# Gate and V of a GLA head in one set of 512-column matmuls, the gate multiplied in ahead of the turn

### Which function is being tuned?

```python
h = rms_norm(x, pre_norm_w) * (1 + scale) + shift
q, k, v, g, gate_lr, z, xbc, dt_raw = split(h @ w_in)
q = q * DK ** -0.5
log_a = log_sigmoid(gate_lr @ gla_gate_w2 + gla_gate_b) / 16
b = cumsum(log_a)                        # within a chunk
att = tril((q * exp(b)) @ (k * exp(-b)).T)
o = att @ v + (q * exp(b)) @ S           # S: state, 128 x 256
S = S * exp(b_last) + (k * exp(b_last - b)).T @ v
o = rms_norm(o, gla_norm_w) * silu(g)
...                                      # Mamba-2 group: y
mixed = concatenate([o, y]) @ w_out
x = x + gate * rms_norm(mixed, post_norm_w)
```

### What does the change do?

G and V of a head share one block of weights, `w_t`, four units wide. From step 1 on, each of the four token tiles is multiplied with all four units at once: 96 matmuls of 512 columns a step, G in the first 256 columns of the bank and V in the other 256, both with tokens on the partitions. ScalarE empties such a bank with two copies of 256 columns. SiLU of step n - 1 is taken at slot 0 of step n. VectorE multiplies O by its root and by SiLU(G) in one instruction ahead of the turn; behind the turn ScalarE multiplies by the norm's weight and writes y. Units 2 to 5 can be overwritten only when the last unit of a head is done, so their splitting moves to the end of the head's last step and to slots 0, 1 and 2 of the next step. The step 0 and the tail are rewritten to match; step 0 keeps 256 columns a matmul.

```diff
-    UQ, UK, UG, UV = 0, 1, 2, 4
+    UQ, UK, UT = 0, 1, 2
-    W_SLOTS = tuple(2 * u + 3 for u in range(UV))
-    V_SLOTS = (1, 3)
+    W_SLOTS = (3, 5, 3 * TB - 1)
+    T_SLOTS = (0, 1, 2)
-        w_v = w[:, UV:U].rearrange(...)
+        w_t = w[:, UT:U].rearrange(...)
-        gz = sb("gz", [P, 2, 2, B1])
+        gz = sb("gz", [P, 2, TB, DV])
...
 sync, main():
+                    if s == 0 and n > 0:
+                        load_w(h, 4)
+                        load_w(h, 5)
...
-                            for u in ((2,), (3, 4), (5,), ())[q]:
+                            for u in ((), (2,), (3,), ())[q]:
                                 load_w(h + 1, u)
...
 scalar, w_high(h, u):
-                wait(act, unit_done, (h * NB - 1) * U + (u + 1 if u < UV else U))
+                wait(act, unit_done, (h * NB - 1) * U + (u + 1 if u < UT else U))
...
 scalar, evacuate(n, u), from step 1 on:
+                    t = u - UT
+                    wait(act, gated_ready, (n - 1) * TB)
+                    act.activation(gz[:, n % 2, t, :], ps[:, PROJ + u % 2, 0:DV], ACT.Copy)
+                    wait(act, kv_done, (n - 1) * TB + t + 1)
+                    act.activation(v[:, t, :], ps[:, PROJ + u % 2, DV:2 * DV], ACT.Copy).then_inc(unit_out, 1)
...
-            def normed(r, t):
+            def square(r, t):
...
                 act.activation(squares[:, :], ps[:, O, 0:DV], ACT.Square, scale=1.0 / 16.0,
                                accum_out=ms[:, :]).then_inc(ms_ready, 1)
-                act.wait_ge(rstd_ready, m + 1)
-                wait(act, ot_done, m)
-                act.activation(o_n[:, :], ps[:, O, 0:DV], ACT.Copy, scale=rstd[:, :]).then_inc(on_ready, 1)
+            def weighted(r, t):
+                m = r * TB + t
+                act.wait_ge(ot_done, m + 1)
...
+                if t == 0:
+                    wait(act, y_stored, r * 48)
+                for f in range(2):
+                    last = act.activation(y[:, t, f, :], o_turned[:, f * P:(f + 1) * P], ACT.Copy,
+                                          scale=norm_col[:, f:f + 1])
+                last.then_inc(y_ready, 1)
...
 scalar, step(n):
+                    if n > 0 and i == 0:
+                        silu_gate(n - 1)
                     if n > 0 and i % 3 == 1:
-                        normed(n - 1, i // 3)
+                        square(n - 1, i // 3)
+                    if n > 0 and i % 3 == 2:
+                        weighted(n - 1, i // 3)
...
-                    if i == 7:
-                        silu_gate(n)
...
 vector:
             def gated(r, t):
                 m = r * TB + t
-                dve.wait_ge(ot_done, m + 1)
...
-                for f in range(2):
-                    last = dve.scalar_tensor_tensor(
-                        out=y[:, t, f, :], in0=o_turned[:, f * P:(f + 1) * P], scalar=norm_col[:, f:f + 1],
-                        in1=gz[:, r % 2, f, t * P:(t + 1) * P], op0=ALU.mult, op1=ALU.mult)
-                last.then_inc(y_ready, 1)
-                if t == TB - 1:
-                    difference(r * TB + TB)
+                dve.wait_ge(rstd_ready, m + 1)
+                wait(dve, ot_done, m)
+                dve.scalar_tensor_tensor(out=o_n[:, :], in0=ps[:, O, 0:DV], scalar=rstd[:, :], in1=gz[:, r % 2, t, :],
+                                         op0=ALU.mult, op1=ALU.mult).then_inc(gated_ready, 1)
...
 vector, step(n), behind the slots:
+                if n > 0:
+                    difference(n * TB)
...
 tensor, half_unit(n, u, half), from step 1 on:
-                    t = (u - UV) * 2 + half
-                    for k in range(KT):
-                        for i, (a, b) in enumerate(PASSES):
-                            mm = pe.matmul(ps[:, PROJ + u % 2, half * DV:(half + 1) * DV],
-                                           hl[:, par, k, a, t * P:(t + 1) * P], w_v[:, k, b, :],
+                    t = u - UT
+                    for k in range(half * KT // 2, (half + 1) * KT // 2):
+                        for i, (a, b) in enumerate(PASSES):
+                            mm = pe.matmul(ps[:, PROJ + u % 2, :], hl[:, par, k, a, t * P:(t + 1) * P], w_t[:, k, b, :],
                                            start=(k == 0 and i == 0), stop=(k == KT - 1 and i == 2))
...
 tensor, turn(r, t):
-                pe.wait_ge(on_ready, m + 1)
+                pe.wait_ge(gated_ready, m + 1)
...
 scalar, tail:
-            for u in range(UV, U):
-                w_high(GH, u)
+            silu_gate(STEPS - 1)
+            w_high(GH, 3)
+            w_high(GH, 4)
```

More of the change, by code:

```diff
@@ L199, in front @@
         code = sb("code", [P, T], F32R)
-        w_v = w[:, UV:U].rearrange("p u k c n -> p (u k c n)").rearrange("p (k c n) -> p k c n", k=KT, c=2)
+        w_t = w[:, UT:U].rearrange("p u k c n -> p (u k c n)").rearrange("p (k c n) -> p k c n", k=KT, c=2)
         w2 = sb("w2", [P, GH * DK], F32R)
@@ L298, in front @@
         ms_ready = sem("f_ms_ready"); mse_ready = sem("f_mse_ready"); rstd_ready = sem("f_rstd_ready")
-        att_cleared = sem("f_att_cleared"); odd_on_ready = sem("f_odd_on_ready")
-        on_ready = sem("f_on_ready"); ot_done = sem("f_ot_done"); y_ready = sem("f_y_ready"); diff_ready = sem("f_diff_ready"); y_stored = sem("f_y_stored")
+        att_cleared = sem("f_att_cleared")
+        gated_ready = sem("f_gated_ready"); ot_done = sem("f_ot_done"); y_ready = sem("f_y_ready"); diff_ready = sem("f_diff_ready"); y_stored = sem("f_y_stored")
         def part(u, p):
-            return w[:, u, :, p, :] if u < UV else w_v[:, :, p, (u - UV) * P:(u - UV + 1) * P]
+            return w[:, u, :, p, :] if u < UT else w_t[:, :, p, (u - UT) * P:(u - UT + 1) * P]
         def column(h, u):
@@ L422, in main @@
                         sp.dma_start(post_row, post_norm_w[0:1, :]).then_inc(rows_loaded, 16)
+                for u in (4, 5):
+                    load_w(GH, u)
             if part == 0:
@@ L486, in rstd_of @@
                 pool.wait_ge(mse_ready, m + 1)
-                wait(pool, on_ready, m)
+                wait(pool, gated_ready, m)
                 pool.tensor_tensor(rstd[:, :], mse[:, :], neg_half[:, 0:1], ALU.pow).then_inc(rstd_ready, 1)
@@ L609, in evacuate @@
                     dst = qk[:, u - UQ, :]
-                elif u in (UG, UG + 1):
-                    wait(act, y_ready, (n - 1) * TB)
-                    dst = gz[:, n % 2, u - UG, :]
-                else:
-                    wait(act, kv_done, (n - 1) * TB + (u - UV) * 2 + 2)
-                    dst = v[:, (u - UV) * 2:(u - UV) * 2 + 2, :].rearrange("p t n -> p (t n)")
+                elif n == 0:
+                    t = (u - UT) % 2 * 2
+                    dst = (gz[:, 0, t:t + 2, :] if u < UT + 2 else v[:, t:t + 2, :]).rearrange("p t n -> p (t n)")
+                else:
+                    t = u - UT
[3 more added lines that the diff above has]
+                    act.activation(v[:, t, :], ps[:, PROJ + u % 2, DV:2 * DV], ACT.Copy).then_inc(unit_out, 1)
+                    return
                 act.activation(dst, ps[:, PROJ + u % 2, :], ACT.Copy).then_inc(unit_out, 1)
@@ L628, in silu_gate @@
             def silu_gate(n):
-                act.wait_ge(unit_out, n * U + UG + 2)
+                act.wait_ge(unit_out, n * U + U)
                 act.activation(gz[:, n % 2], gz[:, n % 2], ACT.Silu).then_inc(gsilu, 1)
-                act.preload_act_table_set("natural_log_exp_and_others")
+                if n < STEPS - 1:
+                    act.preload_act_table_set("natural_log_exp_and_others")
             def again_high(n, q):
@@ L656, in normed @@
                                accum_out=ms[:, :]).then_inc(ms_ready, 1)
-                act.wait_ge(rstd_ready, m + 1)
-                wait(act, ot_done, m)
-                act.activation(o_n[:, :], ps[:, O, 0:DV], ACT.Copy, scale=rstd[:, :]).then_inc(on_ready, 1)
+            def weighted(r, t):
+                m = r * TB + t
+                act.wait_ge(ot_done, m + 1)
+                if r == 0 and t == 0:
+                    act.wait_ge(loads, 96)
+                if t == 0:
[4 more added lines that the diff above has]
+                last.then_inc(y_ready, 1)
             def load_gate(k):
@@ L710, in step @@
                         soft_gate(n)
+                    if n > 0 and i == 0:
+                        silu_gate(n - 1)
                     if n > 0 and i % 3 == 1:
-                        normed(n - 1, i // 3)
+                        square(n - 1, i // 3)
+                    if n > 0 and i % 3 == 2:
+                        weighted(n - 1, i // 3)
                     if n == 0 and i in (4, 6):
-                        w_high(0, (i - 4) // 2 + UV)
-                    if i in V_SLOTS and s == 0 and n > 0:
-                        w_high(h, UV + V_SLOTS.index(i))
+                        w_high(0, (i - 4) // 2 + 4)
+                    if i in T_SLOTS and s == 0 and n > 0:
+                        w_high(h, 3 + T_SLOTS.index(i))
```

(63 more changed lines are left out.)

### What does the profiler show before the change?

The page is one execution under the profiler, slowest core; times in us unless marked ns, Lnnn a source line. Parts: engine busy times, 40 slices in busy tenths (PEclk is TensorE's granted clock), DMA queues, the critical chain, the costliest instruction groups (busy, mean ns, idle before and its releaser), DMA issues. The chain is left out here.

```text
span 1675.5 us, 27425 instructions
## 1 busy us (share of the span) xinstructions
PE 1612.1 (96%) x9990; PEld 1387.5 (83%) x9990; DVE 1052.7 (63%) x1754; ACT 841.1 (50%) x1496; POOL 396.7 (24%) x449
## 2 busy tenths in 40 slices
PE   5999999999999999998999998999999999999997
PEld 4888888888888888888888887888888878888886
DVE  5545354465444554456777777867777754785996
ACT  5755555545544554464454555555454554234332
POOL 2311000101322222200223222223233220450423
PEclk9899999999999999999999999999999999999999
DMA  9423442264434533334222225322212326765886
GB/s 327 134 93 108 143 125 65 79 189 145 157 126 135 189 121 129 124 104 145 76 71 76 75 75 152 112 85 99 76 69 75 108 97 210 241 237 169 291 288 199
DMA packets 131358, 231.14 MB, mean 138 GB/s; under 512 B 9907, under 2 KB 81859, under 8 KB 126134
## 3 DMA queue, kind: packets, MB, share of 16 engines
q1 hardware_dynamic: 123910, 190.76, 35.2%
q10 hardware_dynamic: 6512, 38.80, 6.2%
q0 software_dynamic: 832, 0.22, 0.3%
HBM read 177.05 MB, written 52.70 MB: 137 GB/s over the span
## 5 line engine op out<-in xcount | busy, mean ns | idle before, releaser
L1155 PE MATMUL ps<-hl,w 128*128 128x512 f32 x1488 | 374.5, 401 | 0.1
L1155 PEld LDWEIGHTS ps<-hl,w 128*128 128x128 f32 x1488 | 275.1, 189 | 56.8 <-issue 1.4
L1870 PE MATMUL ps<-hl,w 128*128 128x256 f32 x2304 | 293.0, 287 | 0.0
L1870 PEld LDWEIGHTS ps<-hl,w 128*128 128x128 f32 x2304 | 280.6, 192 | 7.9 <-issue 7.8
L1161 PE MATMUL ps<-w,hl 128*128 128x256 f32 x1536 | 200.6, 287 | 0.0
L1161 PEld LDWEIGHTS ps<-w,hl 128*128 128x128 f32 x1536 | 190.6, 191 | 2.3
L1874 PE MATMUL ps<-hl 128*128 128x512 f32 x768 | 180.9, 395 | 4.5 <-DVE hl L1710 4.5
L1741 DVE SCALAR_TENSOR_TENSOR c_acc<-c_before,conv_col,c_acc 128x256 f32<-128x256 f32 x288 | 161.5, 563 | 36.9 <-ACT c_acc L1609 30.0
L1874 PEld LDWEIGHTS ps<-hl 128*128 128x128 f32 x768 | 144.7, 190 | 34.5 <-DVE hl L1710 4.7
L2259 PE MATMUL ps<-w,hl 128*128 128x512 f32 x720 | 164.1, 389 | 0.0
L2259 PEld LDWEIGHTS ps<-w,hl 128*128 128x128 f32 x720 | 135.0, 188 | 28.2 <-issue 0.3
(11 more groups left out here) (247 smaller groups left out, 2613.8 us busy)
## 6 DMA issues: line engine op xcount, KB each, us to landing
x_sb<-h SPq DMA_DIRECT2D x52, 512.0 KB, 3.9
w_raw<-in_w_in SPq DMA_DIRECT2D x44, 512.0 KB, 4.7
c_ac<-step_sums ACTq DMA_DIRECT2D x16, 1024.0 KB, 4.6
d_a_raw<-mixed_in SPq DMA_DIRECT2D x29, 512.0 KB, 4.1
c_h_raw<-h SPq DMA_DIRECT2D x56, 256.0 KB, 2.9
d_a_raw<-mixed_in SPq DMA_DIRECT2D x11, 1024.0 KB, 5.0
w_sums<-late ACTq DMA_DIRECT2D x8, 1280.0 KB
w_raw<-w_sums SPq DMA_DIRECT2D x40, 256.0 KB, 3.4
```

The source lines that it names most:

```text
L1155: mm = pe.matmul(ps[:, PROJ + u % 2, :], w[:, u, k, a, :], hl[:, par, k, b, :], start=(k == 0 and i == 0), stop=(k == KT - 1 and i == 2))
L1870: mm = pe.matmul(ps[:, PROJ + u % 2, 0:B2], w[:, u, k, a, :], hl[:, par, k, b, :], start=(k == 0 and i == 0), stop=(k == KT - 1 and i == 2))
```

### What were the times without the change?

| | before |
|---|---|
| kernel, median of 3 runs | 1674.93 us |
| profiled execution, its span | 1675.5 us |
| TensorE matmul busy | 1612.1 us (96%) |
| VectorE busy | 1052.7 us (63%) |
| ScalarE busy | 841.1 us (50%) |
| GpSimd busy | 396.7 us (24%) |
| mean granted TensorE clock | 0.990 |

### What was predicted before the run?

TensorE was taken as the bound, lengthened by whatever holds its queue. Waits of 67 and 34 us plus about 5, less about 7 saved, gave +99 us, a few absorbed: 1770 us, range 1735 to 1798.

### Did it help?

New time over old: 1.0756, so slower.

| | before | after |
|---|---|---|
| kernel, median of four runs each, beside each other | 1674.86 us | 1802.41 us |
| profiled execution, its span | 1675.5 us | 1800.7 us |
| mean granted TensorE clock | 0.990 | 0.967 |

The kernel became slower: the ratio of the times is 1.0756, with a 95% interval from 1.0743 to 1.0769.

What follows compares the result with a forecast made beforehand.

Steps and rivals of the forecast that it cites:

- 34 us on last tiles: Last tile's turn, behind the next step's four products on VectorE: some 2.3 us of wait a step remain, 34 in all.
- 6.2, 3 and 2.3: Waits in us per step: second tile 6.2 in seven steps, near 3 in eight; last tile some 2.3.
- second-tile term: Second tile's turn, behind the gate's scans on VectorE: seven steps at 6.2 us and eight near 3, 67 us.
- 7 us saved by wider matmuls: V's matmuls in fifteen steps: 96 of 256 columns become 48 of 512 a step, about 7 us saved.
- about 5 for later weights at the heads' borders and for the SiLU in the tail: Heads' borders and tail: later weights and the SiLU add about 5 us together.
- a few: Short waits that TensorE already has should absorb a few us of the +99 us sum.
- strongest way to not slower: VectorE reaches both places in time, leaving the saved matmul time alone, 1668 us; chances faster 0.04, same 0.02.
- The earlier split of h: Last tile: ScalarE no longer waits for the root before splitting h; about 1.3 us of the wait goes.

### Why was the prediction right in its direction and wrong in its size?

**Forecast and outcome.** 1770 us was forecast, with a range from 1735 to 1798; 1802.4 us was measured. The direction and its mechanism hold, the size lies above the range.

**The main cause.** The scaling of O ahead of TensorE's turn (its transpose) moved from ScalarE to VectorE, to a place in VectorE's ordered list behind other long work. Two things follow from it: TensorE waits 99.1 us at the turns, and its matmuls run slower for a few us behind most of the waits. With only this order put back in the changed kernel, it took 1691.4 us instead of 1802.4; with only this scaling moved in the kernel before, it took 1808.0, where the kernel before, run beside it, took 1676.0. The new layout, its 512-column matmuls, its copies and its weights cost little beside that: with the order put back, the changed kernel is 15 us slower than the one before.

**The waits were sized well.** From the old trace the forecast put about 67 us on second tiles (where the scaling stands behind the gate's scans in VectorE's list) and 34 us on last tiles (where it stands behind the next step's products). Summed over the timeline after, second tiles wait 54.6 us and last tiles 34.5. The steady waits, 5.62 and 2.67 us at second tiles and 2.45 at last ones, answer to the forecast's 6.2, 3 and 2.3. The second-tile term was 12 us high: the long wait comes in six steps, not seven, and the scans of about 3.5 us and more stand in six steps of the old trace too; the first two steps and step 7 wait for about 1 us or less. That all waits at turns sum to 99.1 us, close to the 101 forecast for these two places, is in part chance: 10.0 us of them stand at first tiles.

**The step that failed: the sum held only waits.** The forecast reasoned that whatever holds TensorE's queue lengthens the step, added up the waits, and priced every matmul behind a wait at its old pace, with 7 us saved by wider matmuls. In fact the projections of the fourteen steps from step 1 to step 15 went from 512.9 to 536.4 us of busy time, though the change makes them cheaper at full clock, and all of TensorE's busy time there grew by 28.1 us. That term, put at nothing, is about as large as the 32 us between forecast and outcome. It is the clock: behind a wait of 5.62 us it was granted at 0.50 and the next half unit (a twelfth of a step's projections) took 4.1 instead of 2.9 us. With TensorE kept at work on constants during the waits of second and last tiles from step 4 on, waits and fill together were no shorter (87.2 us against 79.8 of plain waiting), but the same matmuls of the eleven steps from step 4 to step 15 took 401.4 instead of 428.0 us, and the kernel 1780.0 us. The Trainium skill says of TensorE's clock gate that it knows two states, half and full rate, and that activity releases the lower one ("TensorE: Matmul & The Clock Gate", Part 1); the trace agrees, with 0.50 and 1.00 in it, and values between them, such as 0.73, in single stretches of 2 us between the two.

**The account.** Of the 125.2 us between the two profiled executions: 99.1 of waits at turns, 28.1 of slower busy time in the fourteen steps, 6.1 in the start, 5.4 in the rest of the tail, less 13.5 of TensorE's old idle time in the steps that the new waits replace. The forecast had 101 of waits, about 5 for later weights at the heads' borders and for the SiLU in the tail, and 7 saved, and let the old idle time take "a few" back. The small terms were low: first tiles wait 10.0 us alone (in the 99.1), and step 0 waits 4.72 us for a weight split, which the forecast didn't look at. The first tiles' waits stand in steps 1 to 3 (5.5 us) and in the first steps of heads, 4, 8 and 12 (4.5 us). There the SiLU that the change brings to slot 0 stands on ScalarE together with other work ahead of the squares for the first tile's norm: two copies of the gate's low-rank code in steps 1 to 3, weight splits in 4, 8 and 12. In the nine steps where the SiLU stands there without these, first tiles don't wait.

**The saving is real and small.** About 7 us were forecast for 512 instead of 256 columns a matmul. With VectorE's order put back, the projections of the fourteen steps take 510.6 us against 512.9 before, at a clock of 0.99 against 1.00. In steps without a clock change a half unit takes 2.86 us from its first matmul to the next operation against 2.96, 0.1 us four times a step, and a steady step is 41.36 us long (680.27 to 721.63) against 42.10 before; some 0.45 of that is an old wait for VectorE's products that is gone. So the forecast's "strongest way to not slower", that VectorE gets there in time, is a matter of the order of its list. The 1668 us that the forecast gave for it weren't reached with the order put back: the fourteen steps took 614.8 us against 612.5 before, with 13.6 us of waits at first tiles, and start and tail took 5.4 and 4.9 us more.

**The earlier split of h.** The forecast took about 1.3 us off the last tile's wait, because ScalarE no longer waits for the root before it splits h. That holds: ahead of a last tile the split started 1.80 us behind the half unit's first matmul in the kernel before (575.40 against 573.60 us) and starts 0.33 us behind it after (760.15 against 759.82), and the wait is 2.45 us in eleven of the fifteen steps.

### What carries over to other kernels?

When an operation moves from behind the bottleneck engine to ahead of it, look up when the engine that gets it reaches that place in its list: lateness that cost nothing becomes a wait each time, and moving the new producer ahead of the long work in the same list is the cheap repair. Price a new wait on TensorE by more than its length: behind a wait of 5.6 us the next half unit cost another 1.2 to 1.9 us, and in this kernel the slower matmuls came to 28 us beside 99 of waits. A gain from wider matmuls is read from the distance between matmuls (0.1 us a half unit here), and it can be smaller than one wait a step.

### What did the runs show of the hardware?

The clock fell behind shorter waits too, but not behind all. Two turns after a wait of 2.45 us, in steps 8 and 13 of the kernel after, and the matmuls behind them:

```profile
501.82 0.69 PE L1228 MATMUL ps<-ident,o_n 128*128 128x128 f32 x2 [2.45 <-DVE o_n L934]
502.17 4.39 PE L1171 MATMUL ps<-hl,w 128*128 128x512 f32 x12
...
765.59 3.00 PE L1171 MATMUL ps<-hl,w 128*128 128x512 f32 x12
```

Behind the first the granted clock was 0.50 from 502 to 504 us, behind the second it stayed at 1.00; the waits were equally long. Of eleven such waits of 2.44 or 2.45 us at last tiles, seven were followed by a half unit of 4.05 to 4.43 us and four by one of 2.83 or 2.84. Behind a wait of 3.10 us in step 15 it took 2.85. The first turn of step 1 shows that it isn't the kernel alone: up to there the kernel after and the one with the fill run the same work, and behind waits of 2.16 and 2.17 us the next half unit took 2.75 us in the one profiled execution and 4.34 in the other. What tells the two cases apart the runs don't show. With 5.20 us of fill and 0.65 us of idle time, in step 14, the clock didn't fall (1.00 from 771 to 777 us).

VectorE's four scans take 1.37 us alone and from 3.44 to 4.46 us beside GpSimd's weight sums (4.46 in the kernel before); with the sums moved away the longest single scan was 0.43 us instead of 1.45. The Trainium skill says that a VectorE instruction with two inputs in SBUF contends with a GpSimd instruction that reads SBUF ("SBUF — State Buffer", Who interferes with whom); the scans read two such tiles, and the runs agree.
